# The softmax maxima of an attention job moved one unit further ahead of its row

### What is the reference?

```python
def forgetting_attention(q, k, v, f_logit):
    ...
        s = s + cb[..., None] - cum[:, :, None, :]
        s = jnp.where(causal, s, -jnp.inf)
        p = jax.nn.softmax(s, axis=-1)
        return jnp.einsum('bhqk,bhkd->bhqd', p.astype(vh.dtype), vh)

def sliding_window_sink_attention(q, k, v, sinks):
    ...
    s = jnp.where(mask[None, :, None, None], s, -jnp.inf)
    ...
    p = jax.nn.softmax(jnp.concatenate([s, sink], axis=-1), axis=-1)[..., :-1]
    out = jnp.einsum('bnhgqs,bnshd->bnqhgd', p.astype(vv.dtype), vv)
```

### What does the change do?

The last unit in which a job's maxima may stand is now four units ahead of its first unit, where it was three. The place of the row (first[i] - 2) and the lower bounds of the maxima are worked out as before.

```diff
     for i in reversed(range(len(jobs))):
         maxima = max_units_of(*jobs[i])
-        high = min(first[i] - 3, end)
+        high = min(first[i] - 4, end)
         low = max(first[i - 2], high - len(maxima) + 1) if i >= 3 else high - len(maxima) + 1
         for n, u in enumerate(maxima):
             slots.setdefault(low + n * (high - low + 1) // len(maxima), []).append(("max", *jobs[i], u))
         end = low - (len(maxima) <= high - low + 1)
```

### Where does the old version spend its time?

The page is one execution under the profiler, slowest core; times in us unless marked ns, Lnnn a source line. Parts: engine busy times, 40 slices in busy tenths (PEclk is TensorE's granted clock), DMA queues, the critical chain, the costliest instruction groups (busy, mean ns, idle before and its releaser), DMA issues.

```text
span 2111.0 us, 23731 instructions
## 1 busy us (share of the span) xinstructions
PE 2027.3 (96%) x9200; PEld 1580.6 (75%) x9200; DVE 1102.8 (52%) x1531; ACT 878.6 (42%) x1377; POOL 63.3 (3%) x118
## 2 busy tenths in 40 slices
PE   4999999999989999999999999999999999999997
PEld 1778876656778788888888888887787876776575
DVE  5686657656575655534354333346543454345645
ACT  4433345455553432322243222224524663445642
POOL 1001100000000000000000000000010000000000
PEclk9999999999999999999999999999999998999999
DMA  8335410010204556533333333333331010003043
GB/s 340 100 117 201 161 41 11 0 51 1 91 1 150 190 172 193 173 100 122 123 105 133 97 100 101 119 130 124 128 127 51 30 41 22 29 21 130 1 170 120
DMA packets 63198, 217.12 MB, mean 103 GB/s; under 512 B 6640, under 2 KB 7792, under 8 KB 62832
## 3 DMA queue, kind: packets, MB, share of 16 engines
q1 hardware_dynamic: 48944, 161.07, 22.5%
q0 software_dynamic: 14144, 54.53, 7.5%
HBM read 187.79 MB, written 25.17 MB: 101 GB/s over the span
## 4 chain that ended last, share of the span: by engine, by line
PE 87%; DVE 5%; ACT 3%; DMA 2%; issue 2%; SPq 1%; POOL 0%; DVEq 0%; ACTq 0%
PE ps L921 21%; PE ps L922 21%; PE ps L923 21%; PE ps L1054 9%; PE ps L1031 3%; PE ps L1032 2%; PE ps L998 2%; DMA w_raw<-in_weights 1%; PE ps L1013 1%; DMA cmask<-in_consts 1%; SPq L2240 1%; PE ps L1001 1%; PE ps L1142 1%; PE ps L1125 1%; DVE w_lo L1682 1%
## 5 line engine op out<-in xcount | busy, mean ns | idle before, releaser
L921 PE MATMUL ps<-h_hi,w_hi 128*128 128x512 f32 x1488 | 592.7, 398 | 17.0 <-DVE h_lo L1719 10.8
L923 PE MATMUL ps<-h_hi,w_lo 128*128 128x512 f32 x1488 | 582.7, 392 | 0.0
L922 PE MATMUL ps<-h_lo,w_hi 128*128 128x512 f32 x1488 | 582.3, 391 | 0.0
L1682 DVE TENSOR_TENSOR w_lo<-w_raw,w_hi 128x1024 fp32r<-128x1024 f32 x221 | 270.6, 1225 | 488.5 <-ACT w_hi L1278 487.2
L1278 ACT ACTIVATE w_hi<-w_raw 128x1024 fp32r<-128x1024 f32 x222 | 234.7, 1057 | 507.8 <-DMA w_raw<-in_weights 505.9
L921 PEld LDWEIGHTS ps<-h_hi,w_hi 128*128 128x128 f32 x1488 | 281.9, 189 | 80.8 <-issue 12.5
L923 PEld LDWEIGHTS ps<-h_hi,w_lo 128*128 128x128 f32 x1488 | 280.9, 189 | 59.5
L922 PEld LDWEIGHTS ps<-h_lo,w_hi 128*128 128x128 f32 x1488 | 281.4, 189 | 58.0 <-issue 1.9
L1810 DVE TENSOR_REDUCE mh<-ps 128x1 f32<-128x512 f32 x192 | 124.8, 654 | 147.5 <-PE ps L998 69.0
L921 PE MATMUL ps<-hid_hi,w_hi 128*128 128x512 f32 x352 | 136.9, 389 | 0.0
L922 PE MATMUL ps<-hid_lo,w_hi 128*128 128x512 f32 x352 | 136.9, 389 | 0.0
(11 more groups left out here) (311 smaller groups left out, 2644.5 us busy)
## 6 DMA issues: line engine op xcount, KB each, us to landing
w_raw<-in_weights SPq DMA_DIRECT2D x222, 512.0 KB, 3.5
ada_next<-in_ada POOLq DMA_DIRECT2D x32, 512.0 KB, 4.8
ada_last<-in_ada POOLq DMA_DIRECT2D x24, 512.0 KB, 4.3
ada_first<-in_ada SPq DMA_DIRECT2D x8, 1024.0 KB, 14.9
m_scratch<-y POOLq DMA_DIRECT2D x12, 512.0 KB, 5.7
xt<-in_x SPq DMA_DIRECT2D x2, 2048.0 KB, 16.9
y<-m_scratch SPq DMA_DIRECT2D x4, 1024.0 KB, 5.9
x_again<-in_x SPq DMA_DIRECT2D x16, 256.0 KB, 3.7
```

The lines of the kernel that those rows point to most:

```text
L921: e.matmul(o, w_hi[slot][:, tile_of(kw)], hi, start=start, stop=False)
L922: e.matmul(o, w_hi[slot][:, tile_of(kw)], lo, start=False, stop=False)
L923: return e.matmul(o, w_lo[slot][:, tile_of(kw)], hi, start=False, stop=stop)
L1682: return e.tensor_tensor(dst, src, hi.bitcast(F32), ALU.subtract)
```

### What were the times without the change?

| | before |
|---|---|
| median of 3 | 2107.11 us (2102.16 to 2107.14) |
| profiled execution, its own time | 2112.83 us |
| its span | 2111.0 us |
| TensorE matmul (PE) busy | 2027.3 us (96%) |
| VectorE (DVE) busy | 1102.8 us (52%) |
| ScalarE (ACT) busy | 878.6 us (42%) |
| full attention, first and last score matmul | 299.2 to 538.8 us |
| band and fox attention, first and last score matmul | 1614.0 to 2002.1 us |
| mean granted TensorE clock | 0.987 |

### Faster or slower?

The edit cost 1.3% of the run time.

| | before | after |
|---|---|---|
| median | 2104.91 us (4 runs, 2102.16 to 2107.14) | 2132.37 us (4 runs, 2131.35 to 2136.68) |
| profiled execution, its own time | 2112.83 us | 2132.9 us |
| its span | 2111.0 us | 2131.1 us |
| PE busy | 2027.3 us | 2026.0 us |
| first score of the windowed attention to first maximum of fox | 1614.0 to 1746.5, 132.5 us | 1611.9 to 1763.7, 151.8 us |

The ratio is 1.0129, 95% interval 1.0105 to 1.0153: slower by 27.5 us. The profiled execution of before was itself 8 us above its median, so the spans show only 20.1 us of the 27.5.

A forecast was written before the change was run, and what follows sets the result against it. TensorE, busy 96% of the span, was taken to bound the kernel, so its waits are paid in full. 2107 us plus 44 for 13 windowed jobs less 4 gained gave 2147 us, range 2124 to 2160.

The forecast's parts named there:

- The main cause: Windowed stage: both maxima of a job share one unit; the second waits for ScalarE's row copy, 1.9 us of TensorE.
- The count of jobs: Windowed stage: high and low coincide for 13 jobs, the fourth to the sixteenth, and each pays.
- The stand of 1.9 us a job: Windowed stage: TensorE stands 1.9 us at a job's second maximum, waiting for the row copy.
- the clock adds to it: Windowed stage: granted clock falls to 0.60 to 0.68 over 4 us after each wait, adding 1.5 us a job.
- its other case: Windowed stage: the clock keeps its level over the stands; cost 25 us less the gain, about 2128 us.
- side terms: Outside the main cost: 3.1 us of late-maximum waits and perhaps a clock dip gained; 1 to 2 us possibly lost at fox.
- The gain: L1013's waits on a late maximum, 3.1 us in two times, go, perhaps with a clock dip; 4 us in the sum.
- Maxima heaped up at the change to fox and key parts needed sooner: At the change to the forgetting attention, heaped maxima and a key part needed a unit sooner may cost 1 to 2 us.
- Steady stretches of whole-row attention: Whole-row attention: one maximum per unit before and after, VectorE's order hardly changes; no effect expected.
- The strongest way to a faster kernel: Windowed stage: ScalarE copies the row before the second maximum, nothing stalls, L1013's 3.1 us and a clock dip go; 2102 us.

### Why was the prediction right in its cause and too high in its size?

**The main cause, forecast and shown.** The time rose by 27.5 us. In the windowed attention, whose jobs have only two units, the change puts both maxima of a job into one unit, behind the row transpose of the job before. Two helper banks are used in turn, so the second maximum needs the bank of that transpose, and ScalarE copies the row out of it only after an exp, a logarithm and another exp. TensorE waited 13 times, 17.5 us in all, where it had not waited before. With only the windowed attention changed the kernel took 2127.28 us, 22.8 us more than before; with the full change and the row copy moved ahead of the logarithm and exp, TensorE's and VectorE's order untouched, those waits fell to 2.0 us and the time to 2113.99 us.

With the row copy first in both kernels the change still cost 16.1 us (2113.99 against 2097.91 us), so the held bank is the main cause and not the only one.

**The count of jobs.** The forecast had 13 of the 16 windowed jobs pay a wait. It came out exactly: 13 waits.

**The stand of 1.9 us a job was somewhat too large.** The forecast had TensorE stand 1.9 us in each. The waits are 0.9 to 1.65 us, 1.35 us on average (17.5 / 13). The stretch from the first windowed score to the first maximum of the forgetting attention (fox) took 151.8 us, against 130.9 us with all but the windowed attention changed: 20.9 us, or 1.6 us a job, where the forecast had 13 x 1.9 = 25 us. I had read 1.9 us from one place in the trace, which is like the worst: four of the 13 waits are of 1.65 us. Of the 20.9 us, 17.5 are the waits and 3.4 us are longer busy time of PE (132.4 against 129.0 us). The matmuls themselves are no longer: their lengths in that stretch add up to 236.4 us (754 of them) after the change and to 237.3 us (760) with the windowed attention left alone. Busy time is shorter than that sum because neighbours overlap, and each stop ends the overlap. The last matmul ahead of a wait takes 0.28 us, and without a wait the next starts 0.04 us after that one has begun (1680.85 and 1680.89 us in the trace before); that is 0.24 us a stop, an estimate, or 3.1 us for 13.

**The step that failed is "the clock adds to it".** The forecast had the granted clock fall behind every one of the 13 waits. I took the clock of 0.60 and 0.68 behind two waits of 1.8 and 1.9 us as the rule and added 1.5 us a job, 19.5 us in all. The granted clock stayed at 1.00 through the whole windowed stage, in windows in which PE was busy 17 of 20 us. The run with the windowed attention alone changed shows the rule false even for the same place: the wait of 1.79 us at the start of fox left the clock at 1.00, one of 1.67 us some 12 us later had 0.70 behind it. The forecast named a level clock as its other case, 2128 us, and the measured 2132 us lies by that one. That it lies so near is in part luck: the stands were put 4 us too high there, and the side terms missed by more in the other direction.

**The side terms.** The gain, from a windowed maximum that is no longer late for its row transposes, was put at 4 us. The wait of the transposes on a windowed maximum fell by 1.2 us only, from 3.1 to 1.9 us: six short waits of 0.4 us at most came where two long ones went. Maxima heaped up at the change to fox and key parts needed sooner were put at 1 to 2 us and left out of the sum. They cost more: with all but the windowed attention changed the kernel was 7.0 us slower, with new waits of 3.8 us on the key parts and 2.5 us on the heap.

**Steady stretches of whole-row attention** were expected to cost nothing. From the first to the last full score it was 239.6 us before, 242.4 us after and 240.7 us with all but the windowed attention changed. The 3.8 us by which the changed kernel is late at that point are down to 0.6 us at the end of the memory stage behind it (its last transposes start at 634.4 and 635.0 us).

**The strongest way to a faster kernel** was that ScalarE has the row copied before TensorE gets to the second maximum. The trace of after shows the opposite, a copy that starts 1.0 us after the first maximum has ended (1646.04 to 1647.06). Even with the copy first, waits of 0.2 to 0.4 us stay in 7 of the 13 jobs.

The Trainium skill says in "Perfetto Trace Analysis", section "Optimization Strategy", that the same gap repeating over a stretch on the engine that should be saturated can mean that there isn't enough on-chip memory for the next tile. This case's trace agrees so far as it shows 13 like gaps, all ended by the release of one of two PSUM banks; more banks were not tried, and an earlier release gave most of the time back. The Trainium skill's page "Perfetto Trace Analysis" in its section "Matmuls" has independent groups rotate through banks so that reading one out overlaps the next group. Here the two banks do rotate, and still TensorE stood 1.65 us for one in the trace after the change, since ScalarE had other work in front of the read-out.

### What carries over to other kernels?

Where a deadline is moved by one slot and the lower bound is not, look at the shortest job, where two steps then fall into one slot. Where steps rotate through n buffers, count what stands between a step and the one n before it, and what the reader has in its queue ahead of the release; filler that stood there may have hidden it. If steps must be heaped up, put the release first in the reader's order: that gave back 18.4 of 27.5 us here, and 6.6 us in the kernel before. Test such a repair on both kernels: beside the repaired kernel before, the change still cost 16.1 us.

### What did the runs show of the hardware?

The granted clock does not follow from one wait. Thirteen waits of 0.9 to 1.65 us, one about every 11 us, with PE busy some 85% of the time, left it at 1.00; a wait of 1.67 us at the start of fox had 0.70 behind it in one run, where another of 1.79 us some 12 us before it had 1.00. What differs between them stays open. At this place it moved the span by up to 8.4 us from one kernel to the next, a third of the effect studied, so a comparison of two spans alone would have misjudged it (20.1 us by the spans, 27.5 us by the medians). Executions of the one kernel before differ by as much: 2100.77 to 2101.00 us at a mean granted clock of 0.992, 2108.69 to 2109.83 us at 0.987.

A stop of TensorE cost more than the idle time shown: 17.5 us of waits went with 3.4 us more busy time, since the matmul ahead of a stop has no other over its end.

ScalarE took 0.58 us to copy a row of 1x512 out of PSUM, and 0.60 us for the exponents of a whole 128x512 tile.
